# The FFN norm and the router's products, moved into the two mixers' output stages

**Profiler page.** How to read it: one execution, slowest core, us unless ns; L and a number is a source line. 1 busy time by engine, 2 the same in 40 slices (tenths; PEclk the granted TensorE clock), 3 DMA queues, 4 the chain that set the end, 5 groups by cost and what they waited for, 6 DMA issues and landing times. The chain is left out here.

```text
span 2923.5 us, 31462 instructions
## 1 busy us (share of the span) xinstructions
PE 2668.8 (91%) x11906; PEld 2070.4 (71%) x11906; DVE 1888.3 (65%) x2550; ACT 1530.9 (52%) x1707; POOL 178.3 (6%) x158
## 2 busy tenths in 40 slices
PE   6999989983999999988989998698957999999998
PEld 5888868773888888876855443354846888888877
DVE  4112233446899888976443888664267889889964
ACT  4122120122787788765333555455126887887864
POOL 0000000001111111100000000100001111111100
PEclk8999989996999999998999999799978999999999
DMA  3222253225999999985011000001047999999851
GB/s 145 104 80 105 77 194 101 73 67 214 356 383 386 386 384 379 373 325 204 27 42 58 1 29 1 10 1 51 7 169 278 385 378 377 383 388 387 336 222 51
DMA packets 129541, 578.62 MB, mean 198 GB/s; under 512 B 28912, under 2 KB 32880, under 8 KB 74736
## 3 DMA queue, kind: packets, MB, share of 16 engines
q1 hardware_dynamic: 110096, 543.02, 48.7%
q0 software_dynamic: 19296, 33.60, 3.1%
HBM read 549.28 MB, written 63.96 MB: 210 GB/s over the span
## 5 line engine op out<-in xcount | busy, mean ns | idle before, releaser
L1340 DVE TENSOR_TENSOR exp_w_lo<-experts_raw,exp_w_hi 128x2048 fp32r<-128x2048 f32 x400 | 909.3, 2289 | 147.2 <-ACT exp_w_hi L1337 144.9
L1337 ACT CAST exp_w_hi<-experts_raw 128x2048 fp32r<-128x2048 f32 x400 | 762.3, 1913 | 185.7 <-PE exp_ph L355 89.9
L353 PE MATMUL exp_ph<-exp_w_hi,exp_xT_hi 128*128 128x512 f32 x1200 | 477.3, 398 | 5.7 <-DVE exp_xT_lo L1328 5.5
L355 PE MATMUL exp_ph<-exp_w_hi,exp_xT_lo 128*128 128x512 f32 x1200 | 470.7, 392 | 0.0
L354 PE MATMUL exp_ph<-exp_w_lo,exp_xT_hi 128*128 128x512 f32 x1200 | 470.1, 392 | 0.0
L353 PE MATMUL exp_py<-exp_w_hi,exp_small 128*128 128x512 f32 x672 | 270.9, 403 | 16.5 <-DVE exp_small L1334 8.3
L355 PE MATMUL exp_py<-exp_w_hi,exp_small 128*128 128x512 f32 x672 | 265.4, 395 | 0.0
L353 PEld LDWEIGHTS exp_ph<-exp_w_hi,exp_xT_hi 128*128 128x128 f32 x1200 | 227.9, 190 | 52.7 <-DVE exp_xT_lo L1328 6.7
L354 PE MATMUL exp_py<-exp_w_lo,exp_small 128*128 128x512 f32 x672 | 265.0, 394 | 0.0
L355 PEld LDWEIGHTS exp_ph<-exp_w_hi,exp_xT_lo 128*128 128x128 f32 x1200 | 227.0, 189 | 48.7
L354 PEld LDWEIGHTS exp_ph<-exp_w_lo,exp_xT_hi 128*128 128x128 f32 x1200 | 227.3, 189 | 45.2
(11 more groups left out here) (334 smaller groups left out, 3909.3 us busy)
## 6 DMA issues: line engine op xcount, KB each, us to landing
experts_raw<-in_moe_w SPq DMA_DIRECT2D x400, 1024.0 KB, 7.8
gm_in_chunks<-in_a_w_in SPq DMA_DIRECT2D x8, 2048.0 KB, 8.6
gmlp_rows<-gin_act_out SPq DMA_DIRECT2D x64, 256.0 KB, 2.0
gout_v<-gmlp_rows SPq DMA_DIRECT2D x16, 512.0 KB, 5.0
gout_u<-gmlp_rows SPq DMA_DIRECT2D x16, 512.0 KB, 3.9
gout_raw<-in_a_w_out SPq DMA_DIRECT2D x16, 512.0 KB, 8.8
xn_rows<-ffn_xn SPq DMA_DIRECT2D x16, 512.0 KB, 2.6
experts_raw<-in_ple_w_gate SPq DMA_DIRECT2D x8, 1024.0 KB, 7.1
```

The costliest lines, as they stand in the source:

```text
L353: nc.tensor.matmul(out, x[0], w[0], start=first, stop=False)
L355: return nc.tensor.matmul(out, x[1], w[0], start=False, stop=last)
L1337: return nc.scalar.copy(w_hi[:, slot], raw[:, source])
L1340: return nc.vector.tensor_tensor(w_lo[:, slot], raw[:, source], w_hi[:, slot].bitcast(F32), ALU.subtract)
```

**Old kernel.**

- median of 3 runs: 2926.3 us (2925.27 to 2928.93)
- profiled execution: 2925.29 us, span 2923.5 us
- PE busy: 2668.8 us, 91%
- VectorE (DVE) busy: 1888.3 us, 65%
- ScalarE (ACT) busy: 1530.9 us, 52%
- ffn norm stage, layer 0: about 639.5 to 671.4 us of the span
- ffn norm stage, layer 1: about 2131.5 to 2163.1 us of the span
- gMLP output stage, last part, one tile: 13.85 us

**Computes.**

```python
def rmsnorm(x, g):
    return x * lax.rsqrt(jnp.mean(x * x, axis=-1, keepdims=True) + EPS) * g

for i in range(DEPTH):
    hn = rmsnorm(h, mix_norm[i])
    h = h + (chunk_gmlp(hn, ...) if i == 0 else dsa_attention(hn, ...))   # both end in "@ w_out"
    h = h + hier_moe(rmsnorm(h, ffn_norm[i]), moe_w_group[i], ...)
    ...

def hier_moe(xs, ...):                       # xs: 1024 tokens x 1024
    g_logits = xs @ w_group + b_group        # 4 groups
    e_logits = xs @ w_expert + b_expert      # 32 experts
    ...                                      # top group, top 2 experts in it, sort, expert FFNs
```

**Patch.**

`stage_norm` is no longer called between mixer and routing. A class `RowNorm` holds its steps for one tile, and both output stages place them between their own steps: in the gMLP stage the norm of tile t is done while the product of tile t+1 runs (second half of the width), in the attention stage while the following products run. The attention stage goes through its last four tiles one tile at a time rather than four first halves, then four second halves. The router's product now holds the turned tile as weights and moves the 36 router columns, so the logits have tokens on the partitions and the turn in `stage_route` is gone. The gMLP stage's output PSUM goes from two tiles of 1024 to three banks of 512, and its additions to `h` from one of 1024 columns to two of 512. In the attention stage the norm's buffers lie in the memory of the weights as loaded, and four split input tiles are held, not five. The store of the normed rows is issued by ScalarE. A part of the constants is loaded in `stage_route` instead of at the start.

```diff
+class RowNorm:
+    def turn(self, pe, t):
+        pe.wait_ge(self.xn_ready, t + 1)
+        if t:
+            pe.wait_ge(self.xT_ready, t)
+        for k in range(KD):
+            last = nc.tensor.transpose(self.px[:, k * P:(k + 1) * P], self.xn[t % 2][:, k::KD], self.core.ident[:])
+        last.then_inc(self.x_turned, 1)
+    def route(self, pe, t):
+        pe.wait_ge(self.xT_ready, t + 1)
...
+        for k in range(KD):
+            last = nc.tensor.matmul(self.logits[:, t], self.xT[t % 2][:, k * P:(k + 1) * P], self.router.w[:, k], start=k == 0, stop=k == KD - 1)
+    def square(self, act, t, added, value):
+        act.wait_ge(added, value)
+        nc.scalar.activation(self.junk, self.core.h[:, t], ACT.Square, accum_out=self.ss[:, t:t + 1]).then_inc(self.squares, 1)
+    def root(self, act, t):
+        act.wait_ge(self.inv_ready, t + 1)
+        nc.scalar.activation(self.rstd[:, t:t + 1], self.inv[:, t:t + 1], ACT.Sqrt).then_inc(self.rstd_ready, 1)
+    def keep(self, act, t):
+        act.wait_ge(self.x_turned, t + 1)
+        act.dma_start(self.xn_d[t * P:(t + 1) * P, :], self.xn[t % 2]).then_inc(self.stored[t % 2], 16)
...
+        nc.scalar.copy(self.xT[t % 2], self.px).then_inc(self.xT_ready, 1)
+    def mean(self, dve, t):
...
+    def scale(self, dve, t):
+        dve.wait_ge(self.rstd_ready, t + 1)
...
+        nc.vector.scalar_tensor_tensor(self.xn[t % 2], self.core.h[:, t], self.rstd[:, t:t + 1], self.gain_b, ALU.mult, ALU.mult).then_inc(self.xn_ready, 1)

 def stage_gmlp_out(...)
-        po = ps("po", [P, 2, D])
+        po = ps("po", [P, 3, BANK])
+        row = RowNorm(..., pz[:].rearrange("p a n -> p (a n)"))
...
                 def product(j):
                     half, t = divmod(j, NT)
-                    if j >= 2:
-                        pe.wait_ge(o_added, j - 1)
                     for n in range(2):
+                        if 2 * j + n >= 3:
+                            pe.wait_ge(o_added, 2 * j + n - 2)
+                        if n and j > NT:
+                            row.turn(pe, j - NT - 1)
...
+                    if j > NT:
+                        row.route(pe, j - NT - 1)
...
+                row.turn(pe, NT - 1)
+                row.route(pe, NT - 1)
...  # ScalarE, per j
                     keep(j)
+                    if j > NT:
+                        t = j - NT - 1
+                        row.square(act, t, o_added, 2 * j)
+                        row.root(act, t)
+                        row.keep(act, t)
...  # VectorE, per j
                         gate(j + 1)
+                    if j > NT:
+                        row.mean(dve, j - NT - 1)
+                        row.scale(dve, j - NT - 1)
                     if j + 2 < NJ:
                         normalise(j + 2)

 def stage_attend_out(...)
-    GROUP, XB = 4, 5
-    steps = [(g + t, half) for g in range(0, NT, GROUP) for half in range(2) for t in range(GROUP)]
+    GROUP, XB = 4, 4
+    steps = [(t, half) for half in range(2) for t in range(GROUP)] + [(t, half) for t in range(GROUP, NT) for half in range(2)]
+    whole = {steps.index((t, 1)): t for t in range(NT)}
...  # TensorE, after the product of step j
+                    if j - 2 in whole:
+                        row.route(pe, whole[j - 2])
+                    if j - 1 in whole:
+                        row.turn(pe, whole[j - 1])
...  # ScalarE, per step j
+                    if j in whole:
+                        row.square(act, whole[j], added, j + 1)
+                        row.root(act, whole[j])
+                    if j - 1 in whole:
+                        row.keep(act, whole[j - 1])
...  # VectorE, per step j
+                    if j in whole:
+                        row.mean(dve, whole[j])
+                        row.scale(dve, whole[j])

 def stage_route(...)
-                pe.wait_ge(lgT_ready, 1)
-                for t in range(NT):
-                    last = nc.tensor.transpose(pl[:, t], lgT[:, t * P:(t + 1) * P], core.ident[0:NL, 0:NL])
-                nc.scalar.copy(lgT[:], router.logits[:]).then_inc(lgT_ready, 1)
-                link(v.tensor_tensor(lg[:], pl[:], over_tiles(bias[:], NL), ALU.add))
+                link(v.tensor_tensor(lg[:], logits[:], over_tiles(bias[:], NL), ALU.add))
```

More of the change, by code:

```diff
@@ L92, in __init__ @@
         self.ident = ctx.enter_context(nc.sbuf_tensor("ident", [P, P], F32))
-        self.crow = ctx.enter_context(nc.sbuf_tensor("crow", [P, N_CROW], F32))
+        self.crow = ctx.enter_context(nc.sbuf_tensor("crow", [P, C_MORE], F32))
         self.gates = ctx.enter_context(nc.sbuf_tensor("gates", [P, NT, 2], F32))
@@ L211, in _ @@
                 if first_loads is not None:
-                    sp.dma_start(core.crow[:], crow_d.to_broadcast([P, N_CROW])).then_inc(constants_in, 16)
+                    sp.dma_start(core.crow[:], crow_d[:, 0:C_MORE].to_broadcast([P, C_MORE])).then_inc(constants_in, 16)
                 for load in ahead:
@@ L445, in _, with __init__, load, stored_all @@
                         nc.vector.tensor_tensor_reduce(junk[:], act_out[:, j % 3], act_out[:, j % 3], 1.0, 0.0, ALU.mult, ALU.add, squares[:, c - GM_CHUNKS, t:t + 1]).then_inc(squared, 1)
-def stage_gmlp_out(core, uv_d, squares, v_gain, w_s, b_s, w_out, cmat_d):
+class RowNorm:
+    def __init__(self, core, sem, gain, xn_d, router, logits, gain_b, xn, xT, junk, small, px):
+        self.core, self.gain, self.xn_d, self.router, self.logits = core, gain, xn_d, router, logits
+        self.gain_b, self.xn, self.xT, self.junk, self.px = gain_b, xn, xT, junk, px
+        self.ss, self.inv, self.rstd = (small[:, i] for i in range(3))
+        self.gain_in, self.squares, self.meant, self.inv_ready, self.rstd_ready = (sem(n) for n in ("row_gain_in", "row_squares", "row_meant", "row_inv_ready", "row_rstd_ready"))
+        self.xn_ready, self.x_turned, self.xT_ready, self.routed = (sem(n) for n in ("row_xn_ready", "row_x_turned", "row_xT_ready", "row_routed"))
+        self.stored = [sem(f"row_stored{i}") for i in range(2)]
+    def load(self, sp):
+        sp.dma_start(self.gain_b, self.gain.to_broadcast([P, D])).then_inc(self.gain_in, 16)
+        self.router.load(sp)
+    def stored_all(self, sp):
+        for done in self.stored:
+            sp.wait_ge(done, 16 * (NT // 2))
+    def turn(self, pe, t):
+        nc = self.core.nc
+        pe.wait_ge(self.xn_ready, t + 1)
[5 more added lines that the diff above has]
+    def route(self, pe, t):
+        nc = self.core.nc
+        pe.wait_ge(self.xT_ready, t + 1)
+        if t == 0:
+            pe.wait_ge(self.router.loaded, 64)
+        for k in range(KD):
+            last = nc.tensor.matmul(self.logits[:, t], self.xT[t % 2][:, k * P:(k + 1) * P], self.router.w[:, k], start=k == 0, stop=k == KD - 1)
+        last.then_inc(self.routed, 1)
+    def square(self, act, t, added, value):
+        nc = self.core.nc
+        act.wait_ge(added, value)
+        if t:
+            act.wait_ge(self.squares, t)
+        nc.scalar.activation(self.junk, self.core.h[:, t], ACT.Square, accum_out=self.ss[:, t:t + 1]).then_inc(self.squares, 1)
+    def root(self, act, t):
+        nc = self.core.nc
+        act.wait_ge(self.inv_ready, t + 1)
+        nc.scalar.activation(self.rstd[:, t:t + 1], self.inv[:, t:t + 1], ACT.Sqrt).then_inc(self.rstd_ready, 1)
+    def keep(self, act, t):
+        nc = self.core.nc
+        act.wait_ge(self.x_turned, t + 1)
+        act.dma_start(self.xn_d[t * P:(t + 1) * P, :], self.xn[t % 2]).then_inc(self.stored[t % 2], 16)
+        if t >= 2:
+            act.wait_ge(self.routed, t - 1)
+        nc.scalar.copy(self.xT[t % 2], self.px).then_inc(self.xT_ready, 1)
+    def mean(self, dve, t):
+        nc = self.core.nc
+        dve.wait_ge(self.squares, t + 1)
+        nc.vector.tensor_scalar(self.ss[:, t:t + 1], self.ss[:, t:t + 1], 1.0 / D, EPS, ALU.mult, ALU.add).then_inc(self.meant, 1)
+        dve.wait_ge(self.meant, t + 1)
+        nc.vector.reciprocal(self.inv[:, t:t + 1], self.ss[:, t:t + 1]).then_inc(self.inv_ready, 1)
+    def scale(self, dve, t):
+        nc = self.core.nc
+        dve.wait_ge(self.rstd_ready, t + 1)
+        if t == 0:
+            dve.wait_ge(self.gain_in, 16)
+        if t >= 2:
+            dve.wait_ge(self.x_turned, t - 1)
+            dve.wait_ge(self.stored[t % 2], 16 * (t // 2))
+        nc.vector.scalar_tensor_tensor(self.xn[t % 2], self.core.h[:, t], self.rstd[:, t:t + 1], self.gain_b, ALU.mult, ALU.mult).then_inc(self.xn_ready, 1)
@@ L450, in stage_gmlp_out @@
+def stage_gmlp_out(core, uv_d, squares, v_gain, w_s, b_s, w_out, cmat_d, gain, xn_d, router, logits):
     nc, h = core.nc, core.h
@@ L470, in stage_gmlp_out @@
         pz = ps("pz", [P, 2, BANK])
-        po = ps("po", [P, 2, D])
+        po = ps("po", [P, 3, BANK])
+        row_gain, row_xn, row_xT, row_junk, row_small = sb("row_gain", [P, D]), sb("row_xn", [P, 2, D]), sb("row_xT", [P, 2, D]), sb("row_junk", [P, D]), sb("row_small", [P, 3, NT])
```

(108 more changed lines are left out.)

**Estimate beforehand.** Each layer was taken as a TensorE-bound output stage, then a norm stage in series. Saving 23.3 us and giving back 16 leaves net 7 us per layer, 14 in all: 2912 us, range 2903 to 2922.

**After the run.** New time over old: 0.9967, so close to no change.

The changed kernel takes 2918.9 us (median of 13 runs, 2914.9 to 2922.5) against 2928.9 us for the kernel before (13 runs beside them): ratio 0.9967, 95% interval 0.9959 to 0.9975. That is 10.0 us less, with an interval of about 7 to 12 us. The forecast was 14 us less.

What follows compares the result with a forecast made beforehand.

Steps and rivals of the forecast that it cites:

- The norm stage shrinks to the chain of one tile: Between last output product and routing, about 32.8 us per layer falls to the last tile's chain, 9.5 us; saves 23.3 us.
- What comes back inside the stages: In the output stages, seven tiles' transposes (1.0 us) and products (1.3 us) join a full PE stream: 16 us per layer.
- The wait feared in the gMLP stage: PE might wait for the norm chain; it ends about 5 us after the product's start, turn at 5.6 us: just fits.
- The strongest case for a slower kernel: Chain 1.5 us late at each of 14 inner tiles, PE stalls 21 us, time 2933 us; slower by over 0.2%: 0.04.
- Nothing counted for the removed turn of the logits: In routing, the logits no longer need turning; the forecast put no gain on this.

**Why the prediction was right, and by how much it missed.**

The forecast was a net gain of 14 us, 2912 us, with a range of 2903 to 2922. The kernel went from 2928.9 to 2918.9 us, a gain of 10.0 us (ratio 0.9967, 0.9959 to 0.9975). The forecast counted from 2926.3 us, so 2.6 of the 6.9 us between 2912 and 2918.9 are the starting point and 4.0 are the gain itself.

**The main cause, stated outright.** From the last addition of an output stage to the first instruction of routing on VectorE, the kernel before needed 33.6 us in layer 0 and 32.5 in layer 1; the changed one needs 11.9 and 11.3. That is 42.8 us saved. In exchange TensorE, which was already busy for 93.1 of 94.2 us and 54.4 of 54.4 us in these stages, carries the transposes and the router's products, and the stages grew by 16.6 and 17.2 us. Of the 42.8 us, 33.8 are given back, and 9.0 are left. The same kernel profiled a second time gives 7.0 by the same sum: 1.5 us went to a short fall of TensorE's clock in the first stage, and 0.5 to a lower clock in the second tail.

**The norm stage shrinks to the chain of one tile.** Right in kind. The forecast gave the tail 9.5 us and the saving 23.3 us per layer; measured were 11.9 and 11.3 us, and 21.6 and 21.2 us saved. The step that missed is this term: it priced the last tile's transposes at 1.16 us and its products at 1.3, as at the full clock. TensorE waits 2.2 us for the addition, the square, the root and the scale, and in layer 0 the granted clock is at 0.50 by its next instruction, the lower of its two levels, 1.2 GHz (in layer 1 it fell during the transposes in one execution, which took 1.47 us, and before them in another). The transposes then take 1.97 us instead of 1.05, the products 3.63 instead of 1.87. With matmuls of no use put into the two gaps of each tail, the clock stayed at 1.00, the tails measured 9.48 and 9.30 us, and the kernel took 2912.5 us against 2918.6 beside it. That is 14.9 us under the kernel before. That it comes so close to the 14 forecast, and the tails to 9.5, is luck in part: the products take 1.97 us even then, where 1.3 was put, and of the 6.1 us only 5.0 are found in the tails. What remains of the tails is the chain itself and 0.8 to 1.0 us of the stage's end. The Trainium skill, "TensorE: Matmul & The Clock Gate", Part 1, says that a gate sets TensorE's clock by how busy it has been, half rate when idle; the tails with and without the fillers agree, with a mean granted clock of 0.62 to 0.70 against 1.00.

**What comes back inside the stages.** The forecast said 7 tiles at 2.3 us, 16 us per layer; measured 16.6 and 17.2. Two misses cancel here. A tile costs 2.61 us in the gMLP stage (pitch 16.46 instead of 13.85): 0.91 for the transposes and 1.70 for the products, where 1.0 and 1.3 were estimated. (In the attention stage it is 2.7 us: 13.61 us for a tile instead of two half products of 5.44.) But only six tiles pay for both. The seventh tile's products stand behind the last output product and run while the last tile's chain goes on, so they cost nothing. The 1.3 assumed that moving 36 columns instead of 128 would make the products shorter. It hardly did: from the first product to TensorE's next work it was 1.87 us before and is 1.70 now. The 16 matmuls start 0.106 us apart, and each has a weight load of 128 columns ahead of it. That the load sets this pace fits the numbers but is not isolated by a run. The Trainium skill, "TensorE: Matmul & The Clock Gate", section "LDWEIGHTS (loading the stationary operand)", puts a weight load in ns at its columns divided by 1.2; for 128 columns that is an estimate of 107 ns. The trace agrees at the full clock, with 106 ns from start to start; at a granted clock of 0.50 the same 16 matmuls take 3.63 us instead of 1.87. Doing the products twice cost 1.78 us more per attention tile, so they are paid for in full.

**The wait feared in the gMLP stage.** It was thought just to fit, and it does: the scaled tile is ready 1.1 us before TensorE comes to transpose it (613.87 and 614.97 us), and no wait for it is in the trace of either stage, the last tile aside. The strongest case for a slower kernel, a chain 1.5 us late at every tile, did not come up.

**Nothing counted for the removed turn of the logits.** Right: from routing's first instruction on VectorE to the first use of the logits it is 1.9 and 2.2 us before, 2.2 and 2.2 after, since the load of a constant matrix from memory ends last there in both.

**Not explained by the change.** The stages it does not touch vary between executions: the expert stage of layer 0 took 784.4 us in the profiled execution of the changed kernel and 780.6 to 781.2 in the other five profiled executions. The first part of the attention output stage, from its first product to its sixth addition, took 34.5 us before, 35.9 after, 34.3 in the changed kernel profiled again, and 35.9 with the attention stage left as before. These 3.6 and 1.4 us are most of what lies between the 3.7 us of the spans and the 9.0 us of the stages.

**What to carry to other kernels.**

Hiding a stage behind one that TensorE bounds does not hide its TensorE work, and the chain of the last tile stays: here 66 us between the last additions and routing became 23.2 us of tails and 33.8 us of matmuls in place. Do not expect small matmuls to become cheaper by swapping their sides: with 36 columns loaded and 128 moving, 16 of them held TensorE for 1.87 us, with 128 loaded and 36 moving for 1.70. And price a serial tail at the low clock if TensorE waits in it: a few spare matmuls in the gaps took 5.0 us off the two tails, about half of what the whole change gained (6.1 us by the medians).

**What the runs showed of the hardware.**

- After a wait of 2.2 us in a stream that had been busy throughout, the granted clock fell to 0.50 before or during the next transposes, in both layers and in each of five tails without fillers (11.9, 11.9, 11.9, 11.3 and 11.8 us). The wait came right behind 16 products of 36 moving columns. These may have a part in it: with 32 such products ahead the wait was only 0.41 us, and the clock fell too (transposes 1.97 us). The runs do not separate the two. With fillers of 512 columns and a remaining gap of 0.5 us it stayed at 1.00.
- The clock can fall without any gap. With 32 products of 36 moving columns in a row (1.00, then 0.82, then 0.50 in three stretches in which PE was busy for all of the time), the mean clock of the gMLP stage was 0.93, and the 29 us expected for the doubled products became 36.9. Of the 30.4 us by which the two stages grew, the products themselves are 21.4; the other 9 go with the low clock. With 16 in a row the mean was 1.00 in the changed kernel's first trace.
- Single short falls come and go between executions of the same kernel: one in the last gMLP product, 3.5 us at 0.51 after a wait of 1.06 us, made it 1.55 us longer; the other profiled execution of that kernel had the same wait and no fall.
